# Earlier residual transposes, three sums for attention head 2, and later table loads in an eight-core encoder block

## What was changed

Three edits. `transposes(k, 1)` is issued before the last two of the 12 early up groups, and ScalarE's copies stand before the relus of those two. Head 2 (h = STEEP) gets three sums for each tile: the tile's own four key blocks, still with the ramp and no per-key bias; the blocks before; the blocks behind. The last two have no ramp matmuls and use per-key biases and per-query factors, as heads 7 to 3 do. The first of a tile's sums is taken out by copies, the others by a scale-and-add for each of eight (map, query block) parts. The SyncE queue's first loads (tables, lambda, gain, gate bias) wait until the second quarter of x's first tile has landed.

```diff
--- before.py
+++ after.py
@@ -32,7 +32,9 @@
 B_RAMP, B_ROWS, B_BEHIND, B_SLOPE, B_END = 0, 1024, 1408, 1664, 2752
 
 
+
 FLAT = 3
+STEEP = 2
 
 HEADS = (7, 6, 5, 4, 3, 2, 1, 0)
 N_E = 10
@@ -74,6 +76,9 @@
             else:
                 all_of = made["diag"] + made["lo"] + made["hi"]
                 order = {"all": [(x, x["q"]) for x in all_of]}
+                if h >= STEEP:
+                    order = {"all" if cat == "diag" else cat: [(x, x["q"]) for x in made[cat]]
+                             for cat in ("diag", "lo", "hi")}
                 steps += all_of
             for cat, parts in order.items():
                 if not parts:
@@ -542,7 +547,7 @@
                         for x in steps:
                             x["begun"] = x["begun"] or x["pos"] == s["pos"]
                     apart, own = s["kb"] - 4 * s["t"], s["cat"] == "diag"
-                    ramp = s["h"] < FLAT
+                    ramp = s["h"] < STEEP or (own and s["h"] < FLAT)
                     for c in range(2):
                         mm = h.matmul(out=scoreb[e % 2][:, c, 0:128 * (q1 - q0)],
                                       lhsT=kt[c * 64:(c + 1) * 64, s["kb"] * 128:(s["kb"] + 1) * 128],
@@ -782,10 +787,11 @@
                         early = 6 if qd == 0 else 0
                         for i in range(early):
                             up.append(slot())
+                            if i == early - 1:
+                                transposes(k, 1)
                             for fi in range(2):
                                 up_group(i, fi, 0)
                         if early:
-                            transposes(k, 1)
                             for i in range(early):
                                 for fi in range(2):
                                     up_group(i, fi, 1)
@@ -934,6 +940,8 @@
 
             @block.sync
             def _(h):
+
+                h.wait_ge(ld_xq[0][1], 16)
                 h.dma_start(out=tabs, in_=tabs_d).then_inc(ld_tabs, 16)
                 h.dma_start(out=lamt.rearrange("p a b -> p (a b)"),
                             in_=lam4.rearrange("a b -> (a b)").partition_broadcast(128)).then_inc(ld_lam, 16)
@@ -1108,11 +1116,13 @@
                     relu(0, 0, 0)
                     relu(0, 1, 0)
                     deviations(4, 8)
-                    for b, fs in enumerate(((2,), (3, 4), (5, 6), (7, 8, 9, 10, 11))):
+                    for b, fs in enumerate(((2,), (3, 4), (5, 6), (7, 8, 9))):
                         cast(1, b)
                         for f in fs:
                             relu(0, f, 0)
                     copy_x1(1)
+                    relu(0, 10, 0)
+                    relu(0, 11, 0)
                     for qd in range(4):
                         if qd == 0:
                             for f in range(12):
@@ -1447,18 +1457,18 @@
     tabs = np.zeros((128, T_END), dtype=np.float64)
     for h in range(NH):
 
-        before, after = 511, 0
+        before, after = (511, 0) if h >= FLAT else (0, 511)
         for apart in range(-12, 4):
-            if h < FLAT:
+            if h < STEEP:
                 tabs[:, T_LO + (apart + 12) * 8 + h] = SLOPES[h] * 128 * min(apart, 0)
-            else:
+            elif h >= FLAT or apart < 0:
                 tabs[:, T_LO + (apart + 12) * 8 + h] = (SLOPES[h] * (128 * apart + p - before))[:, 0]
         for apart in range(1, 32):
-            if h < FLAT:
+            if h < STEEP:
                 tabs[:, T_HI + (apart - 1) * 8 + h] = -SLOPES[h] * 128 * max(apart - 4, 0)
-            else:
+            elif h >= FLAT or apart >= 4:
                 tabs[:, T_HI + (apart - 1) * 8 + h] = (-SLOPES[h] * (128 * apart + p - after))[:, 0]
-        for qb in range(4 if h >= FLAT else 0):
+        for qb in range(4 if h >= STEEP else 0):
             tabs[:, T_QLO + qb * 8 + h] = (-SLOPES[h] * (128 * qb + p - before))[:, 0]
             tabs[:, T_QHI + qb * 8 + h] = (SLOPES[h] * (128 * qb + p - after))[:, 0]
     return tabs.astype(np.float32)
```

## The computation

```
s = q k^T / 8 ;  bias = -slope_h * |q_pos - k_pos| ;  slope_h = 2^-(h+1)     (8 heads, two maps each)
w = softmax(s0 + bias) - lam * softmax(s1 + bias) ;  o = w @ v ; RMS norm per head
merged = gate_a * (attn @ w_branch_attn) + gate_s * (spatial_gating(u, v) @ w_branch_sg)
x = LN(2^0.25 * x + merged @ w_o)
x = LN(2^0.25 * x + relu(x @ w_up)^2 @ w_down)
```

## Where the time went without the edit

| what | value |
|---|---|
| time, median of 3 runs | 4113.9 us (lowest 4113.71) |
| profiled execution: its own time / span of its slowest core | 4113.03 us / 4111.5 us |
| spans of the 8 cores | 4106.3 to 4111.5 us |
| TensorE (PE) busy | 4039.8 us, 98% |
| VectorE (DVE) / ScalarE (ACT) busy | 1211.2 us, 29% / 1152.5 us, 28% |
| chain that ended last | PE 96%, DVE 1%, ACT 1%, DMA 1%, issue 1% |
| wide matmuls L659 / L671 | 1668.9 us x7680 / 1217.9 us x5632 |
| ramp matmuls L556 | x284, from 1001.4 to 1184.4 us |
| q and k projections L507, idle before them | 28.0 us, of which 22.5 on loads of x (xt) |

### Its profile

The page is one execution under the profiler, slowest core; times in us unless marked ns, Lnnn a source line. Parts: engine busy times, 40 slices in busy tenths (PEclk is TensorE's granted clock), DMA queues, the critical chain, the costliest instruction groups (busy, mean ns, idle before and its releaser), DMA issues.

```text
span 4111.5 us, 66940 instructions; the slowest of 8 cores (4106.3 to 4111.5 us)
## 1 busy us (share of the span) xinstructions
PE 4039.8 (98%) x26870; PEld 2083.3 (51%) x26870; DVE 1211.2 (29%) x2087; ACT 1152.5 (28%) x1426; POOL 181.9 (4%) x348
## 2 busy tenths in 40 slices
PE   7999999999999999999999999999999999999998
PEld 4666666666654444444444444444444444444443
DVE  0123223233345222532112122562125312121227
ACT  0377778887652111120100001021110300001010
POOL 1000000000000000000000000000000000000000
PEclk9999999999999999999999999999999999999999
DMA  9614426031166444953434436584449543434342
GB/s 158 96 29 77 67 40 101 6 62 30 33 113 128 77 78 77 194 109 72 80 75 76 78 73 106 118 195 88 82 72 180 110 90 72 81 74 81 74 82 82
DMA packets 63528, 361.21 MB, mean 88 GB/s; under 512 B 6912, under 2 KB 11392, under 8 KB 28928
## 3 DMA queue, kind: packets, MB, share of 16 engines
q0 software_dynamic: 49536, 303.01, 42.5%
q1 hardware_dynamic: 13696, 53.92, 4.3%
HBM read 638.92 MB, written 20.97 MB: 160 GB/s over the span
## 4 chain that ended last, share of the span: by engine, by line
PE 96%; DVE 1%; issue 1%; ACT 1%; DMA 1%; POOL 0%; DVEq 0%; ACTq 0%; POOLq 0%
PE ps L659 40%; PE ps L671 30%; PE ps L584 8%; PE ps L507 8%; PE ps L504 5%; PE ps L547 5%; DMA sb_arena<-w_qkv 1%; PE ps L556 0%; ACT sb_arena L1005 0%; PE ps L691 0%; PE ps L566 0%; DVE sb_arena L1179 0%; ACT sb_arena L1092 0%; PE ps L600 0%; DVE sb_arena L1300 0%
## 5 line engine op out<-in xcount | busy, mean ns | idle before, releaser
L659 PE MATMUL ps<-sb_arena 128*128 128x512 bf16 x7680 | 1668.9, 380 | 12.4 <-ACT sb_arena L1092 9.5
L671 PE MATMUL ps<-sb_arena 128*128 128x512 bf16 x5632 | 1217.9, 379 | 0.0
L659 PEld LDWEIGHTS ps<-sb_arena 128*128 128x128 bf16 x7680 | 751.3, 98 | 917.5 <-issue 20.7
L671 PEld LDWEIGHTS ps<-sb_arena 128*128 128x128 bf16 x5632 | 551.0, 98 | 664.0
L1005 ACT ACTIVATE sb_arena<-ps,sb_arena 128x1024 bf16<-128x1024 f32 (+3 forms) x770 | 731.5, 1006 | 205.0 <-PE ps L547 145.2
L1102 ACT ACTIVATE sb_arena<-ps 128x512 f32<-128x512 f32 x256 | 152.0, 596 | 1379.5 <-PE ps L659 1379.5
L584 PE MATMUL ps<-sb_arena 128*128 128x129 bf16 x5774 | 394.8, 220 | 5.8 <-DVE sb_arena L1179 5.1
L584 PEld LDWEIGHTS ps<-sb_arena 128*128 128x128 bf16 x5774 | 338.6, 98 | 84.0 <-issue 58.2
L1324 DVE TENSOR_TENSOR sb_arena<-sb_arena 128x512 bf16<-128x512 f32 x256 | 176.4, 692 | 683.0 <-ACT sb_arena L1102 683.0
L507 PE MATMUL ps<-sb_arena 128*128 128x512 bf16 (+1 forms) x1408 | 347.0, 382 | 28.0 <-DMA sb_arena<-xt 22.5
L1336 DVE TENSOR_TENSOR sb_arena<-sb_arena,ps 128x512 f32<-128x512 f32 x192 | 131.8, 686 | 449.3 <-PE ps L671 449.3
(11 more groups left out here) (76 smaller groups left out, 1163.6 us busy)
## 6 DMA issues: line engine op xcount, KB each, us to landing
sb_arena<-w_up POOLq DMA_DIRECT2D x64, 1024.0 KB, 8.8
sb_arena<-w_dn POOLq DMA_DIRECT2D x64, 1024.0 KB, 8.8
sb_arena<-xt POOLq DMA_DIRECT2D x88, 512.0 KB, 13.2
sb_arena<-w_gate POOLq DMA_DIRECT2D x32, 1024.0 KB, 11.2
sb_arena<-w_o POOLq DMA_DIRECT2D x32, 1024.0 KB, 23.9
sb_arena<-w_br POOLq DMA_DIRECT2D x16, 1024.0 KB, 9.6
sb_arena<-x_own SPq DMA_DIRECT2D x4, 4096.0 KB, 38.1
out<-sb_arena SPq DMA_DIRECT2D x16, 1024.0 KB, 4.5
```

The costliest lines, as they stand in the source:

```text
L659: mm = h.matmul(out=bank[bk], lhsT=w[:, c, :], rhs=x[:, c, :], start=(c == 0), stop=(c == n_c - 1))
L671: mm = h.matmul(out=bank[banks[b]], lhsT=source(8 * k + c, b), rhs=wv[:, c, :], start=(k == 0 and c == 0), stop=(k == 1 and c == 7))
```

## Expected

The prediction took TensorE, busy for 98% of the span, to bound the kernel almost everywhere. Its terms, 14.5 + 9.3 - 2 + 0.5 = 22.3 us, took 4113.9 to 4091.6 us, range 4086 to 4099.

## Measured

About level: a run takes 0.44% less time than it did.

The changed kernel takes 4095.26 us (median of 5, 4094.71 to 4096.07) against 4114.04 us: a ratio of 0.9956, 95% interval [0.9941, 0.9970]. That is 18.8 us or 0.46% less; 4091.6 us was predicted, with a range of 4086 to 4099.

The account below looks back on a forecast made before the run.

Parts of the forecast that it names:

- this term: Second tile's transposes, twice: issuing them earlier removes 9.5 us of TensorE waits and 2 x 2.5 us of lowered clock, 14.5 us gained.
- Its conditions: At the earlier transposes: last cast done by 1779.9, before their start at 1782.5; two groups, 6.9 us, cover ScalarE's copies.
- The clock's price: After each of the two waits on ScalarE's transpose copies: the dropped clock costs another 2.5 us.
- head 2's term: Head 2: 52 of 68 steps lose their ramp pair, 9.3 us gained; seven more changes of sum give 2 us back.
- the pass: Head 2's ramp pairs: a pair runs side by side and costs one pass of 0.216 us, 9.3 us gained in all.
- The 2 us: Head 2: cost added for seven more sum changes awaiting evacuations, given 5.1 us lost at 40 such sums in heads 7 to 3.
- The tables' term: Start of kernel: the tables' bytes only move within the same transfer-bound stretch, 0 to 1 us gained, 0.5 taken.
- The strongest case: Head 2's seven extra changes each stall 2.16 us and drop the clock another 2.5; copies still end last: about 4137 us.

## Looking back

### Why the prediction was right, and where its terms missed

The prediction was 4091.6 us, 22.3 us less than before; measured were 18.8 us less, inside its range.

The main cause of the gain is the earlier transposes. TensorE had twice stood 4.8 us while ScalarE copied eight transposed blocks out, and had then worked at half clock. With that edit alone the kernel took 4097.5 us against 4112.1 us, 14.5 us less, and after attention each core took 2910 us instead of 2924 to 2926 us. The prediction gave this term 14.5 us: 9.5 us of waits and 5.0 us of clock. Its conditions held too: the last cast of LN1's output to bf16 was done 2.3 us before the transposes asked for it, and two up groups of 3.45 us each covered the copies. The first of the two places in the kernel before, core 4 (the second line is a stretch: its us, busy us and instructions of PE, PEld, DVE, ACT and POOL, granted clock, DMA share, GB/s):

```profile
1797.60 8.68 PE L659 MATMUL ps<-sb_arena 128*128 128x512 bf16 x29 [4.76 <-ACT sb_arena L1092]
1797.60:1802.20 4.60, 4.60 (x11) 1.58 (x12) 0.00 (x0) 0.00 (x0) 0.00 (x0) 0.50 0.02 4
```

After the wait the granted clock is 0.50 (1.2 GHz) for 4.60 us, in which 11 matmuls of 512 columns ran, 0.42 us each; at 2.4 GHz 16 of them take 3.45 us, 0.216 us each. The Trainium skill, page "TensorE: Matmul & The Clock Gate", section "Part 1: The HAM clock gate", states 426.7 ns cold and 215.7 ns warm for such a matmul; by that rule the trace agrees.

That the term met 14.5 us to the tenth is in part luck. The clock's price was read on the slowest core, where it was full both times. Three of the eight cores took 2925.4 to 2925.6 us after attention; on the other five one of the two stretches of half clock was shorter, they took 2923.9 to 2924.1 us, and the median core gained 13.8 us.

The step that failed is head 2's term: 9.3 us gained by 43 full ramp passes, 2 us given back, 7.3 us net. With the separate sums alone the kernel took 4106.8 us against 4112.1 us, 5.3 us less. Three sizes were off.

First, TensorE's busy time in head 2 fell by 8.6 us, not 9.3. Counted from each matmul's start to the next one's, less the waits, score and ramp matmuls took 28.2 us before and 19.1 us after, 9.1 us less, so the pass was priced nearly right. But the products with v took 0.6 us longer and the output's transposes 0.3 us, and the projections 0.35 us less. The matmul ahead of a wait is counted with its latency, 0.22 us instead of 0.06, and four of the new waits stand right behind a product with v.

Second, its idle time there rose by 2.3 us (1.9 to 4.2), not 2.0: 1.4 us of waits on the new scale-and-adds, 0.4 us more on the copy of a head's output, 0.5 us more that the profile puts down to nothing. The 2 us had been scaled from 5.1 us of waits in heads 7 to 3, which are waits on the operation that opens a tile's sums; on the scale-and-add, which takes out the new ones, TensorE had waited only 0.2 us. Together this makes head 2 6.2 us shorter on all eight cores (109.9 to 103.7); heads 1 and 0 became 0.3 us longer.

The third was not thought of. The copy of a head's output is awaited for 1.9 us instead of 1.5, since TensorE comes sooner and VectorE's passes take as long as ever. After it the clock fell on two cores of the changed kernel, the two slowest of its profiled execution, and cost each 1.7 us more (eight matmuls in 3.38 us instead of 1.89). It doesn't fall each time: it did on 5 of 40 cores in five profiled kernels with this edit, and on none of 24 in the three without it.

The tables' term was 0.5 us gained; with the later loads alone the kernel took 4112.2 us against 4112.1 us, nothing. The reason given for its smallness was right: TensorE's first matmul came about 4 us earlier, and the transfers that bind this stretch gave it back. What the prediction left out is that the small loads (lambda, gain, gate bias: 128 packets each of 1 KB, 512 B and 128 B) go with a low rate of the large ones on some cores, wherever they stand. In the changed kernel some cores moved 82 to 121 GB/s between 28 and 34 us instead of 158 to 197. With the small loads at the front again and only the 220 KB table moved, that trough was gone, and four cores moved 16 to 45 GB/s in each 2 us between 4 and 8 us instead; with GpSimd's held loads let ahead, it stayed at 28 us. Whether the table beside them is needed for it was not tried. No cost of it shows in the time: the changed kernel with all these loads at the front gained 19.1 us, against 18.8 us, with overlapping intervals. Nor does it alone make a core late: attention began at up to 171.9 us with it, at 171.5 us on one core with all loads at the front, and at 166.4 us on a core that had it.

The Trainium skill, page "DMA: Bandwidth & Descriptors", section "Why small descriptors are slow (HBM only)", names a fixed cost of some 3 cycles for each packet, against one cycle for 32 bytes. An estimate by that page, 3 cycles for each of these 384 packets, is the time of about 37 KB. The trough on core 7 lacks 71 GB/s for 6 us against core 4 before, about 430 KB, so the measurement decides that more than this is at work; what, stays open.

The strongest case the prediction named for a slower kernel was that each change of sum in head 2 stalls for a whole take-out of 2.16 us and drops the clock. It didn't come: the new waits are 5 in head 2, 0.5 us at the longest.

The three edits by themselves add up to 19.7 us. The remaining 0.9 us against 18.8 us is within the intervals, and between groups of runs the kernel before itself moved by 2 us.

### What to carry to other kernels

Where an engine waits for a chain on another one, put independent work between the chain's start and its use: 6.9 us of matmuls behind the transposes were worth 14.5 us, because a long wait is paid again in clock. Work taken out of the bottleneck's stream brings less than its own length when other engines' chains in that stretch stay as long: find the waits that already end there, and add to them what is taken out. And on eight cores count the slowest: with the later loads alone the median core gained 0.5 us and the slowest nothing, so the time showed nothing.

### What the runs showed of the hardware

- A TensorE wait of 1.9 us was followed by half clock on some cores: granted clock 0.66 on average over the 5 us around it on core 7 of the changed kernel (the line below), 1.00 on core 4 at the same instructions after the same wait. It fell so on 5 of 40 cores. After the wait of 1.45 to 1.46 us at this place, and after one of 1.64 to 1.65 us later on, it stayed at 1.00 on all 24 cores of the kernels without the head 2 edit. At both waits of 4.8 to 5.1 us in the kernel before it went to 0.50 on every core.

```profile
1029.00:1034.00 5.00, 3.93 (x12) 1.14 (x12) 2.57 (x6) 0.00 (x0) 0.00 (x0) 0.66 0.07 26
```

- Loads of 16 to 128 KB in small packets beside large ones go with a low rate of the whole core: 82 GB/s in the worst 2 us of core 7, with the engines' busy share down to 0.55. Six cores of that execution fell under 125 GB/s, and core 4 had no such stretch (180 to 204 GB/s from 26 to 34 us). With these loads at the front it was 16 to 45 GB/s from 4 to 8 us on four cores.
